# Key mask of banded attention: added on the scores in PSUM by TensorE, or on the bias table by GpSimd

## The diff under test

The table is no longer touched. ScalarE copies the key mask of one partition twice side by side into `beyond` [1, 392] as f32r, and a row of ones into `ones_r` [1, 69]; both copies stand ahead of the load of the bias table, between the gate's output projection and UP0. For each of the eight score tiles (two heads, 69 x 392 in PSUM) a matmul with one row of contraction, ones times mask, opens the accumulation; the three matmuls of q·k then add to it. VectorE waits for the load of the table and no more for GpSimd's addition. The mask is thus also multiplied by q's norm factor, and stays at 0 or a very large negative number.

```diff
+        beyond = sb("beyond", [1, 2 * WIN], F32R)
+        ones_r = sb("ones_r", [1, NQ], F32R)
...
             product_lo(PAIRS - 1)
-            pool.wait_ge(bias_landed, 16)
-            pool.wait_ge(rows_landed, 16)
-            pool.tensor_tensor(bias[0:NQ, :, :], bias[0:NQ, :, :],
-                               rowp[0:NQ, PR_KEYS:PR_KEYS + WIN].unsqueeze(1).broadcast_to([NQ, HEADS, WIN]),
-                               ALU.add).then_inc(bias_ready, 1)
             stats(2, win)
...
             act.wait_ge(lines_stored, 16)
             act.wait_ge(gated_lo, GROUPS)
+            act.wait_ge(rows_landed, 16)
+            act.activation(beyond[:].rearrange("p (x n) -> p x n", x=2),
+                           rowp[0:1, PR_KEYS:PR_KEYS + WIN].unsqueeze(1).broadcast_to([1, 2, WIN]), ACT.Copy)\
+                .then_inc(beyond_ready, 1)
+            act.activation(ones_r[:], ones[0:1, 0:NQ], ACT.Copy).then_inc(beyond_ready, 1)
             act.dma_start(bias[0:NQ, :, :],
...
-            dve.wait_ge(bias_ready, 1)
+            dve.wait_ge(bias_landed, 16)
             shift_scores(0, range(4))
...
                 pe.wait_ge(mean_ready, 3)
+                pe.wait_ge(beyond_ready, 2)
+                for i in range(4):
+                    pe.matmul(ps[0:NQ, S_BANKS[c][i], 0:2 * WIN], ones_r[0:1, :], beyond[0:1, :], start=True, stop=False)
                 keys_h, keys_l = [x[:, c].rearrange("p x n -> p (x n)") for x in (k_h, k_l)]
                 for i in range(4):
                     tile = slice(i * NQ, (i + 1) * NQ)
                     m = mm3_moved(ps[0:NQ, S_BANKS[c][i], 0:2 * WIN], qt_h[:, c, tile], qt_l[:, c, tile],
-                                  keys_h, keys_l, True, True)
+                                  keys_h, keys_l, False, True)
                 m.then_inc(s_full, 1)
```

More of the change, by code:

```diff
@@ L321, in build @@
         prod_lo = sem("prod_lo")
-        bias_ready = sem("bias_ready")
+        beyond_ready = sem("beyond_ready")
         kv_zeroed = sem("kv_zeroed")
```

## The computation

```python
scores = einsum('bnqhgd,bnkhd->bnhgqk', q, kb) * HEAD_DIM ** -0.5     # q, k are RMS-normed
scores = scores + rel_bias[bucket]                                    # by distance and head
valid = ((dist >= 0) & (dist < WINDOW))[None] & ((blk > 0) | (kk >= BLOCK))
scores = where(valid, scores, -inf)
m = maximum(max(scores, -1), sink)
p = exp(scores - m);  p = p / (sum(p) + exp(sink - m));  o = p @ v
```

## The kernel as it stood

| what | value |
|---|---|
| time, median of 3 runs | 531.29 us (529.24 to 547.39) |
| profiled execution, span of the slowest core (7) | 529.0 us |
| spans of the 8 cores in it | 524.8 to 529.0 us |
| mean granted clock, core 0 / core 7 | 0.950 / 0.920 |
| PE busy | 473.5 us (90%) |
| DVE busy | 429.1 us (81%) |
| ACT busy | 335.2 us (63%) |
| POOL busy | 231.4 us (44%) |
| HBM read | 110.92 MB, 212 GB/s over the span |

### Profiler output for the unedited kernel

One profiled execution on the slowest core, in us unless ns is written; L12 is line 12 of the kernel. 1 busy time (PEld: TensorE's weight loads), 2 busy tenths in 40 slices (PEclk: granted clock), 3 DMA queues, 4 the chain that ended last, 5 costly groups with the idle time before them and its releaser, 6 DMA issues. The chain is left out here.

```text
span 529.0 us, 8060 instructions; the slowest of 8 cores (524.8 to 529.0 us)
## 1 busy us (share of the span) xinstructions
PE 473.5 (90%) x2810; PEld 404.6 (76%) x2810; DVE 429.1 (81%) x680; ACT 335.2 (63%) x580; POOL 231.4 (44%) x219
## 2 busy tenths in 40 slices
PE   4899998997999999999999599997399989798895
PEld 3799988986999999999999499964275545455563
DVE  4656659999667899999999956778879988888982
ACT  5456676565345788877786244556637976866760
POOL 7200016888432124654656721142100477877840
PEclk9799998998899999999999879998569998888887
DMA  8996876898399988777676547775058999999950
GB/s 186 301 198 191 208 222 171 204 225 208 104 292 285 243 264 236 212 230 222 205 213 203 173 141 237 206 233 160 8 152 245 300 329 262 282 257 269 272 171 21
DMA packets 37387, 112.90 MB, mean 213 GB/s; under 512 B 3993, under 2 KB 11593, under 8 KB 37347
## 3 DMA queue, kind: packets, MB, share of 16 engines
q1 hardware_dynamic: 30384, 106.53, 68.9%
q10 hardware_dynamic: 6835, 5.80, 5.6%
q0 software_dynamic: 128, 0.05, 0.1%
HBM read 110.92 MB, written 1.45 MB: 212 GB/s over the span
## 5 line engine op out<-in xcount | busy, mean ns | idle before, releaser
L845 DVE TENSOR_TENSOR w_l<-raw_a,w_h 128x1024 fp32r<-128x1024 f32 x136 | 164.9, 1235 | 20.9 <-ACT w_h L585 20.8
L585 ACT ACTIVATE w_h<-raw_a 128x1024 fp32r<-128x1024 f32 x136 | 139.7, 1050 | 18.1 <-DMA raw_a<-stream 7.7
L1255 PE MATMUL ps<-hn_s,w_h 128*128 128x392 f32 x480 | 144.2, 369 | 0.3
L1256 PE MATMUL ps<-hn_s,w_l 128*128 128x196 f32 x480 | 121.9, 254 | 0.0
L1255 PE MATMUL ps<-act_s,w_h 128*128 128x392 f32 x304 | 93.9, 378 | 7.3 <-DVE h L888 6.4
L1256 PEld LDWEIGHTS ps<-hn_s,w_l 128*128 128x128 f32 x480 | 92.6, 193 | 0.0
L1255 PEld LDWEIGHTS ps<-hn_s,w_h 128*128 128x128 f32 x480 | 91.1, 190 | 1.5 <-issue 1.0
L845 DVE TENSOR_TENSOR w_l<-raw_b,w_h 128x1024 fp32r<-128x1024 f32 x64 | 83.6, 1333 | 10.5 <-ACT w_h L585 10.4
L1256 PE MATMUL ps<-act_s,w_l 128*128 128x196 f32 x304 | 78.7, 259 | 0.0
L585 ACT ACTIVATE w_h<-raw_b 128x1024 fp32r<-128x1024 f32 x64 | 65.1, 1047 | 4.4 <-PE ps L1317 4.4
L1255 PEld LDWEIGHTS ps<-act_s,w_h 128*128 128x128 f32 x304 | 59.8, 197 | 8.3 <-DVE h L888 6.7
(11 more groups left out here) (180 smaller groups left out, 834.9 us busy)
## 6 DMA issues: line engine op xcount, KB each, us to landing
raw_a<-stream SPq DMA_DIRECT2D x136, 512.0 KB, 5.7
raw_b<-stream SPq DMA_DIRECT2D x64, 512.0 KB, 5.3
ring_w<-ws_t ACTq DMA_DIRECT2D x16, 132.0 KB, 4.2
ring_b<-b_s ACTq DMA_DIRECT2D x16, 98.0 KB, 4.6
rel_lines<-line_sb ACTq DMA_DIRECT2D x1, 1138.5 KB, 17.1
h<-x_t SPq DMA_DIRECT2D x8, 130.0 KB, 5.9
bias<-rel_lines ACTq DMA_DIRECT2D x1, 845.2 KB
out<-h SPq DMA_DIRECT2D x2, 138.0 KB
```

What stands on the lines that cost most here:

```text
L585: act.activation(w_h[:, c % RING, :], raw(c), ACT.Copy).then_inc(hi_split, 1)
L845: dve.tensor_tensor(w_l[:, c % RING, :], raw(c), w_h[:, c % RING, :].bitcast(F32), ALU.subtract)\
L1255: pe.matmul(both, stat_h, mov, start=start, stop=False)
L1256: return pe.matmul(both[:, 0], stat_l, mov_h, start=False, stop=stop)
```

## Forecast, written ahead of the run

GpSimd's mask addition delays VectorE's weight splits, pausing TensorE at the first down-projection and halving its clock. Sum: 6.1 + 3.0 - 1.3 - 0.5 = 7.3 us saved, from 531.3 us; forecast 523.5 us, range 519.5 to 528.

## On the chip

Run time went down by 1.3%.

The changed kernel takes 523.18 us (median of 4 runs, 522.32 to 524.13) against 530.26 us for the kernel before on the same chip: ratio 0.9865, 95% interval 0.9845 to 0.9885, or 7.1 us less (6.1 to 8.2 by the interval). Some executions are far slower, with some cores at a lower granted clock; the ratios leave them out, while the median of 530.26 us counts one of 547.39 us among its four.

What follows compares the result with a forecast made beforehand.

Steps and rivals of the forecast that it cites:

- the pause: Entry of the first down-projection: TensorE's 6.43 us standstill shrinks to a residual wait of 0.3 us, about 6.1 us saved.
- the dependences: Rival: the gain comes from another dependence or program order; with addition and matmuls together, time stays near 523 us.
- the amount of data: Rival: VectorE and GpSimd slow each other by data amount; with sixteen short additions, pause near 6 us, time 530 us.
- the half clock after it: First down-projection, behind the pause: about 6.0 us of matmuls at 1.2 instead of 2.4 GHz; 3.0 us saved.
- The price of the mask matmuls: Scores: first half's four hidden, some 0.7 us; second half's four, 0.33 us apart, all on the path, costing 1.3 us.
- The price of ScalarE's copies: Start of the up-projection: two small ScalarE copies cost up to 0.5 us.

## Looking back

### Why the prediction was right

**What bounded the kernel.** The prediction said that one GpSimd addition over 69x3136, 7.82 us long, held up a weight split of VectorE at the entry of the first down-projection, and through it TensorE for 6.43 us. This is the main cause, and it is shown. With the addition taken out and nothing put in, the kernel took 522.73 us against 529.54. With the addition put back beside the new matmuls it took 529.68 us and the pause was 6.45 us. With the same addition cut into sixteen pieces it took 522.75 us. So the dependences and the amount of data are not the cause: the length of the single instruction is. The trace of before says how. VectorE's weight splits on core 7 from 292 to 304 us, with min/median/max length in ns and first and last start:

```profile
L845 DVE TENSOR_TENSOR w_l<-raw_a,w_h x2: 1250/1440/1629, 291.1 to 292.3; 128x1024 fp32r<-128x1024 f32 x2
L845 DVE TENSOR_TENSOR w_l<-raw_b,w_h x2: 1210/4534/7858, 293.9 to 301.7; 128x1024 fp32r<-128x1024 f32 x2
```

The split begun at 293.9, after the addition (292.83), took 7.86 us and ended 1.1 us after the addition did (300.65); a split alone takes 1.21 us, so it made next to no progress in between. The one begun at 292.3, ahead of the addition, took 1.63 us, as it does in the changed kernel (1.62 us). The Trainium skill, SBUF — State Buffer, section "Who interferes with whom", states this as a rule: a VectorE instruction with two SBUF inputs contends with a GpSimd instruction that reads SBUF, and the later one is blocked until the first is done, whole instructions at a time. These traces agree, at 6.6 us of blocking.

**The two terms of the gain.** The prediction counted 6.1 us for the pause and 3.0 us for the half clock after it, 9.1 us. Measured: the pause fell from 6.43 to 0.27 us, the clock stayed at 1.00 from 293 to 312 us where it had stood at 0.50 until about 309.5, and the stretch to the end of the down-projection fell from 62.22 to 53.25 us, 8.97 us.

**The price of the mask matmuls.** The prediction put 1.3 us on the path, all from the second half of the scores. That they are on the path was right, and the size was not a constant. Between VectorE's first and last score operation the changed kernel takes 0.5 us more than the kernel before on five cores (10.35 to 10.9 us) and 1.3 to 1.5 on the three others; against the kernel without addition and matmuls it is 1.0 by medians; with the addition kept beside the matmuls, 0.1 over the kernel before. Four of them take 0.9 us at the level of 2.4 GHz and 1.5 at 1.2 GHz. What differs besides is how many of the twelve matmuls of q·k behind them start at half clock: all twelve in the kernel before, 9 or 10 on those five cores and 12 on the three, 6 to 8 with addition and matmuls together. Issued twice, the mask matmuls cost 2.2 us more.

**The price of ScalarE's copies.** The prediction allowed up to 0.5 us. The stretch up to the end of the up-projection is 145.01 us with them against 144.41 before. But it is 144.61 with the mask matmuls issued twice, which has the copies too, and 144.63 with the addition in sixteen pieces, which hasn't. So their price lies between nothing and 0.6 us, and no run resolves it.

**What the sum left out.** It let every microsecond saved in the down-projection arrive at the end. Part does not. Some 13 us into the last stage TensorE waits for a weight split, which VectorE and ScalarE make only behind their share of the last convolution. The waits on core 0 and core 2 of the changed kernel:

```profile
491.93 0.42 PE L1302 MATMUL ps<-w_h,act_s 128*69 128x512 f32 x1 [2.06 <-DVE w_l L832]
```

```profile
490.23 0.42 PE L1302 MATMUL ps<-w_h,act_s 128*69 128x512 f32 x1 [0.46 <-DVE w_l L832]
```

And the windows ahead of them (core 0, then core 2; the clock is the third number from the end):

```profile
485.00:490.00 5.00, 4.87 (x22) 2.63 (x19) 3.69 (x9) 3.63 (x6) 4.45 (x5) 1.00 0.76 253
```

```profile
483.00:488.00 5.00, 5.00 (x17) 2.81 (x16) 3.71 (x7) 3.94 (x7) 4.75 (x5) 0.66 0.89 263
```

On core 2 a half-clock stretch fell on the matmuls ahead of the wait, which kept TensorE busy while the split was made; on core 0 it ran at full clock, was early and stood for 2.06 us, and the low clock came behind (0.74 from 490 to 495 us). The last stage then takes 35.9 instead of 34.3 us. The wait of 2.1 us was on 4 of 8 cores in the profiled execution of the changed kernel, on 6 without addition and matmuls, on 8 with the matmuls doubled, on 7 with the addition in pieces, and on none in the two kernels that have the long addition (0.5 us there, 1.3 on two cores). In all six kernels the wait is 0.5 us on every core where a half-clock stretch begins six to eight us ahead of its end, and 2.1 us on every core where none does; the two of 1.3 us stood at a clock of 0.81 throughout. So where the pause is gone, the low clock often falls elsewhere much later, and up to 1.6 us went back.

The stretch from the attention's output projection to the end of the second up-projection gave back another 0.5 us by medians (1.0 without addition and matmuls), and the traces show where. The half clock of the softmax lasts on into it. The windows from its first matmul, on core 0 of the kernel before and of the changed one:

```profile
388.00:393.00 5.00, 5.00 (x24) 3.43 (x23) 2.67 (x6) 0.78 (x3) 0.00 (x0) 0.76 0.49 147
```

```profile
382.60:387.60 5.00, 5.00 (x18) 3.03 (x17) 2.67 (x6) 0.78 (x3) 0.00 (x0) 0.60 0.54 165
```

It lasts 1.9 to 2.4 us in the kernel before, where the stretch takes 94.8 to 95.4 us. In the changed kernel it lasts 3.8 to 4.0 us on the five cores whose scores cost little, and the stretch takes 95.6 to 95.8 us there; on the other three it lasts 2.1 to 2.8 us and the stretch takes 95.0 to 95.3 us. The scores and this stretch together take 106.5 to 106.9 us on all eight cores, against 105.2 to 105.7 before: part of what the five cores seemed to save at the scores they lost here. Why the clock comes back later on some cores is not shown.

The total of 7.3 us against 7.1 measured is therefore closer than its terms, and part of that is luck: the scores cost less than was counted, and the last two stages took what no term counted. By medians of cores the terms give 8.97 - 0.60 - 0.54 - 0.51 - 0.78 = 6.54 us (the down-projection, then the stretch up to the up-projection's end, the scores, the second up-projection and the last stage). Against the two lowest runs of the kernel before, 529.20 and 529.24 us, the changed kernel's median is 6.0 us less. In the profiled execution before, the slowest cores, 6 and 7, had a last stage of 36.8 instead of 34.3 us at a granted clock of about 0.81; this may make up the rest, as the time is that of the slowest core, but it is not shown for the other runs.

### What to carry to other kernels

When a VectorE instruction with both inputs in SBUF is much longer than its twins, look for a GpSimd instruction that began ahead of it: the end of the long one sits just behind the end of the other. Cutting the GpSimd instruction into short ones is then worth as much as removing it (522.75 against 522.73 us) and needs no new work elsewhere, as long as nothing waits for GpSimd, whose own time grew from 7.82 to 14.35 us. Removing a pause of TensorE of 6.4 us was worth 9.0 us, since the matmuls behind it ran at half clock; and a saving far upstream can be partly lost where a later stage hands over through other engines.

### What the runs showed of the hardware

- Among the sixteen short additions VectorE's instructions behaved in two ways. The additions into h, with one input in PSUM and one in SBUF, took 0.36 us as ever. The splits (both inputs in SBUF) took up to 1.67 instead of 1.21 us, and those of hn_s (two inputs in SBUF) 0.55 and 0.67 instead of 0.41:

```profile
L888 DVE TENSOR_TENSOR h<-ps,h x3: 363/363/363, 295.5 to 300.0; 128x196 f32<-128x196 f32 x3
```

```profile
L855 DVE SCALAR_TENSOR_TENSOR hn_s<-h,colp,hn_s x2: 550/611/672, 296.4 to 300.2; 128x196 fp32r<-128x196 f32 x2
```

- A matmul with a contraction of one row costs TensorE about what a full one of the same 392 columns does: four start within 0.83 us at full clock, 0.21 us apart, and about 0.36 us apart at half clock, against 0.18 and 0.33 for the 128-row ones.
- In the second feed-forward part the granted clock falls several times though TensorE is busy for 88% of the up-projection and 90 to 94% of the down-projection. Where such a stretch falls relative to a wait is worth 1.6 us.
- VectorE and GpSimd hold each other up in both directions: one addition of 7.82 us made a split take 7.86 instead of 1.21 us, and (with the additions cut by heads) a GpSimd addition over 69x196 took 1.58 instead of about 0.6 us where it began behind a split that was under way.
